# The own keys and one feed-forward piece change their precision path, and the calls their order

### What is the reference?

```python
a = rmsnorm(h, ln_mix[i])
z = a @ w_in[i]
q, k, v, g_out, g_lr, u = jnp.split(z, splits, axis=-1)
gk = jax.nn.log_sigmoid((g_lr @ w_gate_lr[i] + b_gate[i]).astype(jnp.float32)) / GLA_GATE_NORM
o = gla_chunked(q, k, v, gk)     # S_t = exp(gk_t) S_(t-1) + k_t v_t ;  o_t = q_t S_t
o = rmsnorm(o, gla_norm[i]) * jax.nn.silu(g_out)
y_pool = multiscale_pool(u, w_pool[i], pool_scale[i])
h = h + jnp.concatenate([o, y_pool], axis=-1) @ w_out[i]
f = rmsnorm(h, ln_ffn[i])
h = h + (jax.nn.silu(f @ w_ffn_gate[i]) * (f @ w_ffn_up[i])) @ w_ffn_down[i]
e = rmsnorm(h, ln_ple[i])
h = h + jax.nn.sigmoid(e @ w_ple_gate[i]) * (p[i] @ w_ple_proj[i])
return rmsnorm(h, ln_final)
```

### Which lines change?

gb0 joins the split pieces. The keys of the own tile are computed by fp32 matmuls from the unsplit tile times the gain and the unsplit weights. Their sum of squares comes from ScalarE's squares of the transposed tile, added by matmuls with a column of ones, where ScalarE summed over h. h is loaded behind the last of the v pieces. The copies of the queries and of the turned queries and keys go from VectorE to ScalarE, tile 1 is loaded in two halves, the warm-up has six matmuls, and the calls stand in another order on the queue and on three engines. The diff, cut to its core:

```diff
-WHOLE = ('q', 'gb0')
+WHOLE = ('q',)
...
-WARM = 8
+WARM = 6
...
+        own_sq = at("own_sq", [P, KT, P], XK0 + 8 * KB + 4 * KB)
...
             def tile_t(s):
-                if s >= 2:
+                if s >= 3:
                     sp.wait_ge(proj_filled, NTH[f"K{s - 2}"] + 1)
-                sp.dma_start(tile_raw(s), dr["x_t"][s]).then_inc(xt_landed[s % 2], 16)
+                sp.dma_start(xt_raw[s % 2][:], dr["x_t"][s]).then_inc(xt_landed[s % 2], 16)
+
+            def first_t(j):
+                sp.dma_start(xt_raw[1][:, half(j)], dr["x_t"][1][:, half(j)]).then_inc(xt_landed[1] if j else first_landed, 16)
...
+            sp.dma_start(x_own[:], dr["x_t"][0].rearrange("p (k n) -> p k n", k=KT)).then_inc(own_t_landed, 16)
+            key_weights(0)
+            first_t(0)
             sp.dma_start(w_gl_raw[:], dr["w_gl"]).then_inc(gate_w_landed, 16)
-            tile_t(0)
-            key_weights(0)
             key_weights(1)
-            tile_t(1)
-            sp.dma_start(h[:], dr["x_k"][0]).then_inc(own_landed, 16)
+            tile_k(1)
             sp.dma_start(small[:, N_GAIN:N_SMALL], dr["small"][:, N_GAIN:N_SMALL]).then_inc(small_landed, 16)
-            sp.dma_start(xh_raw[:], dr["x_ht"].rearrange("p (k n) -> p k n", k=KT)).then_inc(xh_landed, 16)
-            tile_k(1)
+            first_t(1)
             piece("q")
             tile_t(2)
-            sp.dma_start(c_sums_raw[:], dr["sums"]).then_inc(sums_landed, 16)
             tile_k(2)
             tile_t(3)
-            sp.dma_start(gn_row[:], dr["gla_norm"].broadcast_to([P, DV])).then_inc(row_landed, 16)
+            sp.dma_start(c_sums_raw[:], dr["sums"]).then_inc(sums_landed, 16)
+            sp.dma_start(xh_raw[:], dr["x_ht"].rearrange("p (k n) -> p k n", k=KT)).then_inc(xh_landed, 16)
             tile_k(3)
             piece("u0")
             sp.dma_start(x_halo[:], dr["x_h"]).then_inc(x_halo_landed, 16)
+            piece("u1")
+            sp.dma_start(suffix_raw[:], dr["suffix"]).then_inc(suffix_landed, 16)
+            sp.dma_start(win_own[:], dr["win_own"]).then_inc(win_landed, 16)
             tile_t(4)
+            sp.dma_start(c_masks[:], dr["masks"].rearrange("p (l i) -> p l i", l=NL)).then_inc(masks_landed, 16)
+            piece("g0")
+            tile_t(5)
+            tile_k(4)
             sp.dma_start(p_raw[:], dr["p_t"]).then_inc(p_landed, 16)
-            piece("u1")
-            sp.dma_start(c_masks[:], dr["masks"].rearrange("p (l i) -> p l i", l=NL)).then_inc(masks_landed, 16)
-            sp.dma_start(suffix_raw[:], dr["suffix"]).then_inc(suffix_landed, 16)
-            tile_k(4)
-            tile_t(5)
-            piece("g0")
+            sp.dma_start(win_halo[:], dr["win_halo"]).then_inc(win_landed, 16)
+            sp.dma_start(w_pl[:], dr["w_pool"][0].rearrange("g c d -> c g d")).then_inc(win_landed, 16)
             piece("v0")
+            piece("g1")
             tile_k(5)
-            sp.dma_start(win_halo[:], dr["win_halo"]).then_inc(win_landed, 16)
-            sp.dma_start(win_own[:], dr["win_own"]).then_inc(win_landed, 16)
-            piece("g1")
             tile_t(6)
-            piece("v1")
+            sp.dma_start(gn_row[:], dr["gla_norm"].broadcast_to([P, DV])).then_inc(row_landed, 16)
             tile_t(7)
             tile_k(6)
-            sp.dma_start(w_pl[:], dr["w_pool"][0].rearrange("g c d -> c g d")).then_inc(win_landed, 16)
             tile_k(7)
+            piece("v1")
+            sp.dma_start(h[:], dr["x_k"][0]).then_inc(own_landed, 16)
             piece("o0")
...
-            def key_weights_high():
+            def key_weights_high(j):
...
             def own_square():
-                act.wait_ge(own_landed, 16)
-                A.activation(xk_sq[1][:], h[:], ACT.Square, accum_out=ss[:, 0:1]).then_inc(squared, 1)
+                act.wait_ge(own_t_landed, 16)
+                A.activation(own_sq[:], x_own[:], ACT.Square).then_inc(squared, 1)
...
+            def query_take():
+                act.wait_ge(proj_filled, NTH["Q"] + 1)
+                act.wait_ge(root_ready, NORM_AT[0] + 1)
+                act.wait_ge(proj_taken, NTH["Q"])
+                A.activation(q_tok[:], proj("Q")[:, 0:KEY], ACT.Copy, scale=rs[:, 0:1]).then_inc(proj_taken, 1)
+
+            def turned_take():
+                act.wait_ge(proj_filled, NTH["QKT"] + 1)
+                act.wait_ge(proj_taken, NTH["QKT"])
+                turned = proj("QKT")[:].rearrange("p (n t) -> p n t", n=2 * PAIRS)
+                A.activation(qk_t[:, 0:PAIRS, :], turned[:, 0:PAIRS, :], ACT.Copy, scale=DK ** -0.5)
+                A.copy(qk_t[:, PAIRS:, :], turned[:, PAIRS:, :]).then_inc(proj_taken, 1)
...
-            tile_high(0)
+            own_square()
+            key_weights_high(0)
+            first_high(0)
+            root_guess(0)
+            key_weights_high(1)
             gate_weights_high()
-            key_weights_high()
-            tile_high(1)
-            own_square()
+            tile_square(1)
+            first_high(1)
+            root_guess(1)
             own_high()
-            root_guess(0)
-            tile_square(1)
             token_high(1)
-            root_guess(1)
+            tile_high(2)
             soften(0)
-            tile_high(2)
+            tile_square(2)
+            query_take()
             gate_log_high(0)
-            preceding_high()
-            tile_square(2)
             root_guess(2)
             soften(1)
             level_exp(0, 0)
             level_exp(0, 1)
             tile_high(3)
             level_exp(1, 0)
+            turned_take()
...
+                if first == 0:
+                    dve.wait_ge(own_summed, 1)
+                total = ss[0:rows, first:first + n] if first else pb[0][:, 0:1]
+                V.tensor_scalar(var[0:rows, first:first + n], total, 1.0 / width, EPS, ALU.mult, ALU.add
...
+            def first_low(j):
+                dve.wait_ge(xt_high, j + 1)
+                V.tensor_tensor(xt_lo[1][:, half(j)], xt_raw[1][:, half(j)], xt_hi[1][:, half(j)].bitcast(F32), ALU.subtract
+                                ).then_inc(xt_low, 1)
...
-            def key_weights_low():
-                for kt in range(KT):
+            def key_weights_low(j):
+                for kt in range(4 * j, 4 * j + 4):
                     dve.wait_ge(wk_high, kt + 1)
+                    dve.wait_ge(*((wk_used, kt + 1) if kt < KT - 1 else (proj_filled, NTH["K0"] + 1)))
                     V.scalar_tensor_tensor(out=wk_lo[:, kt, :], in0=wk_raw[:, kt, :], scalar=gain(G_MIX)[:, kt:kt + 1],
                                            in1=wk_hi[:, kt, :].bitcast(F32), op0=ALU.mult, op1=ALU.subtract).then_inc(wk_low, 1)
 
-            def own_folded():
-                dve.wait_ge(xt_low, 1)
-                V.tensor_tensor(xg_raw[:], x_own[:], gain(G_MIX).unsqueeze(2).broadcast_to([P, KT, P]), ALU.mult
+            def own_folded(j):
+                ks = slice(4 * j, 4 * j + 4)
+                dve.wait_ge(own_t_landed, 16)
+                V.tensor_tensor(xg_raw[:, ks, :], x_own[:, ks, :], gain(G_MIX)[:, ks].unsqueeze(2).broadcast_to([P, 4, P]), ALU.mult
...
-            tile_low(0)
-            own_folded()
-            key_weights_low()
-            tile_low(1)
+            own_folded(0)
             variance(0, D)
+            own_folded(1)
             root(0)
+            key_weights_low(0)
+            key_weights_low(1)
+            gate_weights_low()
+            first_low(0)
+            first_low(1)
+            variance(1, D)
+            root(1)
             key_take(0)
-            gate_weights_low()
-            variance(1, D)
             rank_take(0)
-            root(1)
             token_low(1)
-            gate_log(0)
             key_take(1)
             tile_low(2)
+            rank_take(1)
+            gate_log(0)
+            own_low()
+            gate_log_low(0)
+            variance(2, D)
+            root(2)
             preceding_folded()
...
+            def own_norm():
+                pe.wait_ge(squared, 1)
+                pe.wait_ge(ones_set, 1)
+                for k in range(KT):
+                    i = M(pb[0][:, 0:1], own_sq[:, k, :], ones[:], start=k == 0, stop=k == KT - 1)
+                i.then_inc(own_summed, 1)
+
+            def own_keys(part):
+                pe.wait_ge(xg_folded, part + 1)
+                pe.wait_ge(wk_landed[part], 16)
+                for k in range(4 * part, 4 * part + 4):
+                    i = M(proj("K0")[:, 0:KLR], xg_raw[:, k, :], wk_raw[:, k, :], start=k == 0, stop=k == KT - 1)
+                    i.then_inc(proj_filled if k == KT - 1 else wk_used, 1)
+
             def keys(s, part):
 
                 if part == 0:
                     claim(f"K{s}")
-                    pe.wait_ge(xt_low, s + 1)
+                if part == 0 or s == 1:
+                    pe.wait_ge(xt_low, part + 1 if s == 1 else s + 1)
...
-            keys(0, 0)
-            keys(0, 1)
+            own_norm()
```

(196 more changed lines are left out.)

60 lines of the change are left out of this document (23 added, 37 removed).

### What does the profiler show before the change?

One profiled execution on the slowest core, in us unless ns is written; L12 is line 12 of the kernel. 1 busy time (PEld: TensorE's weight loads), 2 busy tenths in 40 slices (PEclk: granted clock), 3 DMA queues, 4 the chain that ended last, 5 costly groups with the idle time before them and its releaser, 6 DMA issues.

```text
span 252.1 us, 3332 instructions; the slowest of 8 cores (247.1 to 252.1 us)
## 1 busy us (share of the span) xinstructions
PE 228.6 (91%) x1236; PEld 186.9 (74%) x1236; DVE 204.5 (81%) x292; ACT 171.1 (68%) x232; POOL 5.8 (2%) x14
## 2 busy tenths in 40 slices
PE   7986947999979999998999999999999979998980
PEld 3485846887969889897786778888878858876870
DVE  0779899599688979997688988999788785977974
ACT  2695598534678959894549877676766648666843
POOL 2003003000000000000000000000000000000000
PEclk9999999799999999999999999999999999999997
DMA  5998899707995741737998999999999999994002
GB/s 122 302 332 297 297 294 290 265 0 205 237 299 157 270 170 46 290 121 303 278 319 286 320 315 367 339 352 338 348 341 325 350 334 351 342 330 196 0 3 83
DMA packets 12128, 64.37 MB, mean 255 GB/s; under 512 B 1488, under 2 KB 2864, under 8 KB 5840
## 3 DMA queue, kind: packets, MB, share of 16 engines
q1 hardware_dynamic: 11824, 63.94, 76.7%
q10 hardware_dynamic: 288, 0.21, 0.3%
HBM read 63.63 MB, written 0.52 MB: 255 GB/s over the span
## 4 chain that ended last, share of the span: by engine, by line
PE 53%; DVE 16%; DMA 15%; issue 9%; ACT 2%; POOLq 1%; POOL 1%; SPq 1%; DVEq 0%; ACTq 0%
PE two_banks L1338 51%; DMA w_raw<-w 7%; DVE w_lo L869 6%; DMA wk_raw<-w_k 3%; DMA c_sums_raw<-sums 3%; DMA xt_raw<-x_t 2%; DVE mt_lo L1035 1%; DVE xk_lo L863 1%; POOLq L128 1%; PE two_banks L1558 1%; POOL c_sums L467 1%; ACT w_hi L483 1%; PE two_banks L1582 1%; DVE attn L959 1%; DVE sig L1099 1%
## 5 line engine op out<-in xcount | busy, mean ns | idle before, releaser
L869 DVE TENSOR_TENSOR w_lo<-w_raw,w_hi 128x2048 fp32r<-128x2048 f32 x47 | 106.2, 2283 | 3.5 <-ACT w_hi L483 3.5
L483 ACT CAST w_hi<-w_raw 128x2048 fp32r<-128x2048 f32 x47 | 89.5, 1917 | 16.1 <-DMA w_raw<-w 16.1
L1338 PE MATMUL two_banks<-w_hi,f_hi 128*128 128x512 f32 x84 | 34.0, 405 | 1.5 <-DVE gu L1089 1.5
L1338 PE MATMUL two_banks<-w_hi,f_lo 128*128 128x512 f32 x84 | 33.0, 393 | 0.0
L1338 PE MATMUL two_banks<-w_lo,f_hi 128*128 128x512 f32 x84 | 33.0, 393 | 0.0
L1338 PE MATMUL two_banks<-wk_hi,xt_hi 128*128 128x272 f32 x64 | 19.1, 299 | 7.8 <-DVE xt_lo L857 5.8
L1338 PEld LDWEIGHTS two_banks<-w_hi,f_hi 128*128 128x128 f32 x84 | 15.8, 188 | 5.8 <-issue 2.4
L1338 PEld LDWEIGHTS two_banks<-wk_hi,xt_hi 128*128 128x128 f32 x64 | 12.0, 188 | 9.7 <-issue 8.3
L1338 PE MATMUL two_banks<-wk_lo,xt_hi 128*128 128x272 f32 x64 | 18.5, 289 | 0.0
L1338 PEld LDWEIGHTS two_banks<-w_lo,f_hi 128*128 128x128 f32 x84 | 15.8, 188 | 3.6
L1338 PEld LDWEIGHTS two_banks<-w_hi,f_lo 128*128 128x128 f32 x84 | 15.8, 188 | 3.5 <-issue 0.2
(11 more groups left out here) (201 smaller groups left out, 471.3 us busy)
## 6 DMA issues: line engine op xcount, KB each, us to landing
w_raw<-w SPq DMA_DIRECT2D x49, 1024.0 KB, 11.0
xt_raw<-x_t SPq DMA_DIRECT2D x7, 512.0 KB, 6.3
xk_raw<-x_k SPq DMA_DIRECT2D x7, 512.0 KB, 8.7
wk_raw<-w_k SPq DMA_DIRECT2D x2, 544.0 KB, 8.8
x_own<-x_t SPq DMA_DIRECT2D x1, 512.0 KB, 5.7
h<-x_k SPq DMA_DIRECT2D x1, 512.0 KB, 10.8
c_sums_raw<-sums SPq DMA_DIRECT2D x1, 512.0 KB, 7.5
c_masks<-masks SPq DMA_DIRECT2D x1, 512.0 KB, 9.4
```

The lines of the kernel that those rows point to most:

```text
L483: A.copy(w_hi[s][:], w_raw[s][:]).then_inc(w_high, 1)
L869: V.tensor_tensor(w_lo[s][:], w_raw[s][:], w_hi[s][:].bitcast(F32), ALU.subtract).then_inc(w_low, 1)
L1338: return nc.tensor.matmul(bank, left, right, start=start, stop=stop, skip_group_check=True)
```

### How long did it take before?

| | |
|---|---|
| time, median of 2 runs (lowest to highest) | 255.67 us (253.16 to 258.18) |
| the profiled execution's own time | 253.94 us |
| its span on the slowest core (cores: 247.1 to 252.1) | 252.1 us |
| TensorE busy | 228.6 us (91%) |
| VectorE busy | 204.5 us (81%) |
| ScalarE busy | 171.1 us (68%) |
| bytes moved, mean rate | 64.37 MB, 255 GB/s |
| chain that ended last: PE, DVE, DMA, issue | 53%, 16%, 15%, 9% |

### What did the forecast say?

TensorE waits for data in front; VectorE is full from 105 to 115 us; the later stage is DMA-bound. Gains sum near 5 us, 4.5 counted off 253.9 us: 249.5 us, range 244.5 to 255.

### Faster or slower?

New time over old: 1.0064, so slower.

The kernel after takes 1.0064 times the kernel before, 95% interval 1.0039 to 1.0090: the median of 34 runs of before is 254.59 us, that of 19 runs of after 256.21 us, so 1.6 us slower. The run profiled took 257.37 us, on the slow side of the 19 (254.25 to 258.00).

What follows compares the result with a forecast made beforehand.

Steps and rivals of the forecast that it cites:

- Own keys begin 2 to 3 us earlier and gain about 1.5 us up to the first rank turn: Front: own keys start on half the key weights, unsplit; cost about 1 us more, begin 2 to 3 earlier, gain 1.5.
- The earlier suffix returns its 1.4 us: Front: loading the suffix matrix earlier, behind u work, should return TensorE's 1.4 us wait on it.
- VectorE's lighter list shortens the tile waits by about 2 us: Front: VectorE loses one tile split and two copies, which should shorten TensorE's xt_lo waits by about 2 us.
- gb0 split counts for nothing: Later stage, called DMA-bound: split saves 0.9 us of TensorE, VectorE gains a 2 us subtraction; nothing counted.
- The late h: Late h, masks and sums delay consumers and the weight stream behind: 3 us net, ending at 257 us; slower given 0.10.

### Why was the prediction wrong?

The kernel got slower by 1.6 us (0.64%, interval 0.39 to 0.90%) where 4.5 us less were forecast. The main cause is VectorE's order of calls at the very front: with it the keys of tile 1 come later on the changed path, not earlier, and the first rank turn (the small transpose behind a tile's keys) moved from 18.5 to 20.9 us in the median of the cores. One edit shows it. With VectorE's split of tile 1's first half called ahead of that of the key weights, and its second half's ahead of that of the gate weights, the first rank turn came at 19.2 and 19.5 us in two profiles, and two runs took 253.28 and 254.19 us, 1.6 and 1.8 us below the kernel before in the same series; the changed kernel's median was 256.21. Over the dies whose four cores all kept a mean clock above 0.95, the median span of a core is 248.6 us with the new order (10 dies), 251.1 in the changed kernel (63 dies) and 250.3 in the kernel before (49 dies). With that order, and idle gaps filled with matmuls on zeros, the change is a gain of 1% (0.9903, interval 0.9860 to 0.9945).

- "Own keys begin 2 to 3 us earlier and gain about 1.5 us up to the first rank turn": this step failed. They began hardly earlier, at 10.2 to 11.2 us by core where it was 10.4 to 11.4. On core 5 the first own product ran at 10.64 us before and at 10.62 us after: two warm-up matmuls went, but ahead of the own keys TensorE now adds up the squares, 16 passes of one column that take 1.84 us. The own keys then took 3.91 us against 3.46; that rise, said to be about 1 us, was 0.45.
- What stands behind them was not in the sum. The key weights are overwritten by their low parts, so VectorE may split them only when the own keys have used them (3.39 us of work), and the gate weights and both halves of tile 1 stood behind that in its order of calls. The first half's high part was ready at 10.3 us on core 5, and its subtraction was issued at 15.88. TensorE, done at 14.5, stood idle for 2.10 us, where it had waited 1.02 before. The Trainium skill (page "TensorE: Matmul & The Clock Gate", section "Architectural detail: the array is 16× 32×32, not 1× 128×128") says that VectorE works its queue strictly first in, first out; the trace agrees: data that were ready 5.6 us earlier waited for their turn.
- The clock had no term in the sum. In the changed kernel four of eight cores fell to half the clock (1.2 of 2.4 GHz) for 3.4 us, beginning at 17 to 19 us, right behind that idle gap of 2.1 to 2.2 us, and reached the first rank turn 1.8 us later than the other four. The gap alone does not decide it: the longest, 2.7 us, stood on a core that kept its clock. Five cores fell for 6.8 us from 40 us on, behind idle gaps of 1.9 and 1.3 us (the second only on these five), and took 23.1 to 23.2 us for the stage from the third to the fourth rank turn where the others took 20.1 to 20.2. The Trainium skill (the same page, section "Part 1: The HAM clock gate (the "warmup" mystery)") says that idleness halves this clock and activity gives it back; these rows agree, and with matmuls on zeros put in the changed kernel's gaps six cores of its profile did not fall before 50 us (the other two ran at 0.81 from 15 us on).
- How the late front reaches the end is shown in part only. Half of the query's products moved behind the second rank turn, and a wait of 1.5 to 2.2 us that TensorE had ahead of the keys of tile 2 went, so the four cores that kept the full clock reached the third rank turn at 29.1 to 29.6 us, as in the kernel before (28.9 to 29.8); the four that lost it came at 30.9 to 31.5. So by then the late start cost something only where the half clock followed it, and a gain of the order of calls that the prediction did not count had made up for the rest.
- How much of the measured loss is the clock's is open. Filling the gaps of the changed kernel alone gave one time, 256.59 us, inside its own spread of 254.25 to 258.00; but on five dies whose cores kept a mean clock above 0.95 its median core took 250.2 us, where the changed kernel has 251.1 and the kernel before 250.3. Filling the kernel before left it at 1.0009 of itself. On top of the new order, filling left the median core where it was (248.9 and 248.6 us).
- "The earlier suffix returns its 1.4 us": the wait went, but it was one core's row taken for all. In the kernel before only two of eight cores waited for the suffix, 1.4 and 1.8 us. On those two GpSimd's rounding of the suffix took 2.2 and 2.0 us, as it began during one of VectorE's subtractions of 2.29 us and ended 0.2 us behind it; on the other six it took 0.3.
- "VectorE's lighter list shortens the tile waits by about 2 us": the sum is near, 5.8 us to 4.0, but the parts go both ways. The wait at the keys of tile 3 fell from 3.3 to 1.9 us on every core, and on the cores with only 3.4 us of half clock, early, the stage from the third to the fourth rank turn fell from 21.6 to 20.1 us. A later wait of 0.2 to 1.9 us went, though five cores now wait 0.2 to 1.6 us in that stage for the gates' low part. The wait at tile 1 rose from 1.0 to 2.1 us.
- "gb0 split counts for nothing": mis-sized. gb0's subtraction stands ahead of the first half of h, and the stage that ends there took 41.8 us with the split and 41.2 without, 0.6 us. The 0.9 us of TensorE that it saves was not seen in the time from there to the first chunk.
- The late h, named as the strongest way to the slower side with 257 us, was not the cause; that the time came out near it, at 256.21, is chance. h landed at 80 to 88 us and was first used at 124 to 133 us.

What stays open: the changed kernel with VectorE's calls reordered had one time in each of two series, so its gain of 1.6 and 1.8 us has no interval of its own; and why one core or another takes up to 30.6 us from the fourth to the seventh rank turn, where it lay at 26 to 28 in most, was followed to the transfer of a token tile (7.0 us from issue to landing there, 4.1 to 6.0 on the others) and not beyond.

### What carries over to other kernels?

When a change takes an operand off the split path, follow its buffer on: an in-place split that now has to wait for the first reader moves everything behind it in that engine's order, so the order of calls has to change with it. Count the small products that stand in front (here 1.84 us for one column) with the matmuls' passes, not with their columns. And for a time set by the slowest of eight cores, look at the cores one by one: a repair that reaches some of them can move the median and not the time, and a wait read from one core's page may not be there on the others.

### What was not expected of the hardware?

- The clock of TensorE fell behind idle gaps of 1.3 to 2.7 us, and for 3.4 or 6.8 us each time; the same kernel in the same execution had it on some cores and not on others (17 us: four of eight, and not on the one with the longest gap).
- A stretch of half clock can be free: 3.4 us of it, beginning at 33 to 36 us, left the stage at 20.1 to 20.2 us, the same as with none at all in the filled kernels (20.1 to 20.8), while 6.8 us from 40 us on cost 3.0 us. The three cores with the early stretch had a wait of 0.5 us where the others had 1.3 us, so some of the slower matmuls' time was time that the others spent waiting.
- Matmuls on zeros in a gap held the clock up: in the changed kernel with VectorE's calls reordered and the gaps filled no core of eight fell before 50 us, and seven or eight of eight did in its two profiles with the new order alone.
- GpSimd's rounding of a 128x128 matrix took 0.3 to 0.4 us, and 1.9 to 2.4 us where it began during a 2.29 us subtraction of VectorE: on two of eight cores of the kernel before and on four of eight with its gaps filled.
